# Hybrid encoder layer on 8 cores: one FFN conv tap moved to ScalarE and GpSimd, batched halo corrections, and the conv diagonals built on GpSimd

## The chip, the cores and the metric

The kernel runs on all 8 cores of one Trainium2 chip. Each core works on 4096 of the 32768 positions (half of one of the 4 sequences) and needs nothing from the others. The metric is the device time of the slowest core in microseconds (us). Of several runs the median counts, and runs of two kernels are compared on the same chip.

## The reference

The layer is a mixer followed by a gated FFN, both behind an RMS norm. What matters here is cut from it:

```python
def reference(x, ...):
    y = rms_norm(h, mix_norm_g[l])
    z = einsum("bsd,de->bse", y, w_in[l]) + b_in[l]          # 1024 -> 2048
    out_a = conformer_conv_group(a_val, a_gate, ...)         # 31-tap causal depthwise conv, LN, silu
    out_b = gmlp_spatial_group(b_u, b_v, ...)                # 128-frame blocks
    h = h + einsum("bse,ed->bsd", concat([out_a, out_b]), w_out[l])
    y2 = rms_norm(h, ffn_norm_g[l])
    up = einsum("bsd,df->bsf", y2, w_up[l])                  # 1024 -> 2 x 2816
    up = causal_dwconv(up, conv_f_w[l], conv_f_b[l])         # 3 taps over positions
    gate, val = up[..., :2816], up[..., 2816:]
    h = h + einsum("bsf,fd->bsd", silu(gate) * val, w_down[l])
    return rms_norm(h, final_norm_g)
```

The three taps of the FFN conv multiply u[t], u[t-1] and u[t-2], each channel with weights of its own. At the left edge of a tile the last two columns of the tile before are needed; they are called the halo here.

## The kernel before

**Tiles.** Channels lie on the 128 partitions, positions along the free dimension. A core has one halo tile of 128 positions (tile 0, which passes through the mixer alone) and eight tiles of 512 (1 to 8). The residual of a tile stays in `xbuf[ti % 2]`, 8 chunks of 128 channels.

**Order of the work.** `_Prog.op` (line 63) records each operation for one engine with the keys that it reads and writes, and works out the semaphore waits; each engine then runs its own list in the order of the program. A list `plan` (from line 638) sets that order: tile 0's and tile 1's mixer, then for each tile the 17 slots of its FFN, with the mixer stages of the next tile put behind slots 5 to 15 by `SLOT_MAP` (line 656). Behind slots 0 and 1 stand the final norm, the store of the tile before and the load of the next x (lines 664 to 673). Slots 0 to 10 are the up projection, one ring unit of two pairs each; slots 11 to 16 are the down projection. The last tile has no mixer stages between its slots.

**Weights.** 23 units of 1 MB pass through 4 ring slots in SBUF (`issue_load`, line 309). The first time a unit is loaded by a DMA from the GpSimd queue, which converts it to bf16, and SyncE stores it to scratch (`scr`); later loads come from scratch over SyncE. `need(u)` (line 330) issues the loads of the next units ahead of a unit's own work, so in tile 1 the four w_up DMAs of a unit stand in GpSimd's queue between the products of two units.

**A pair.** `s_pair` (line 536) makes a gate chunk and a value chunk of 128 channels: 16 matmuls into two PSUM banks (line 546); in tile 1 also 16 small ones for the halo columns, which ScalarE copies to `uh` (lines 547 to 554). ScalarE evicts both banks with tap 2 and the bias (lines 559 to 562). VectorE copies the last two columns of each bank to `uh` for the next tile (lines 563 to 567), and then, gate first and value second, adds tap 1 (511 columns) and tap 0 (510 columns) from PSUM, and corrects the first two columns from the halo in two small instructions (lines 568 to 581). ScalarE takes the Silu of the gate in place (line 582), GpSimd multiplies gate and value into `g` (line 583). `acc` exists twice, for even and odd pairs.

**The diagonals.** The 31-tap conv of the mixer runs on TensorE as 31 matmuls a chunk with diagonal weights (`s_conv`, line 425). Their 124 diagonal matrices are built once, on VectorE, ahead of everything but the masking of the spatial weights (lines 276 to 278). The first user is tile 0's conv. Helpers in the profile: L130 is an activation, L134 a tensor_tensor, L138 a scalar_tensor_tensor, L142 a tensor_scalar, L146 a copy, L169 a matmul, L175 a DMA.

```python
P.op("act", _ACT(out=ag[:, 0:T], in_=ag[:, 0:T], func=AF.Silu), reads=[AK + (0,)], writes=[AK + (0,)])
P.op("pool", _TT(out=g[:, jj, 0:T], in0=ag[:, 0:T], in1=av[:, 0:T], op=ALU.mult),
     reads=[AK + (0,), AK + (1,)], writes=[("g", jj)])
```

Of the kernel before, what the change touches and what calls it, by code (L numbers as in the profile page):

```python
# [6 lines left out]
F32 = mybir.dt.float32  # L7
# [9 lines left out]
TT = 512  # L17
# [163 lines left out]
def build_nc(nt=NT):  # L181
# [29 lines left out]
    with ExitStack() as es:  # L211
# [18 lines left out]
        uh = [sb(f"uh{i}", [128, NFC, 2, 2], F32) for i in range(2)]  # L230
        yh = sb("yh", [128, KD, 2], BF16)
# [44 lines left out]
        for i in range(124):  # L276
            P.op("dve", _TS(out=diag[:, i, :], in0=ident[:], scalar1=vcol(C_CAW + i), scalar2=None, op0=ALU.mult),
                 reads=["ident", "vecs"], writes=[("diag", i // 31)])
# [99 lines left out]
        def mixer_stages(ti, T, is_halo):  # L378
# [46 lines left out]
            def s_conv(ch):  # L425
                def f():
                    b = next_bank(hold=True)
                    st["conv_banks"][ch] = b
                    P.op("pe", _MM([(psb[b][:, 0:T], diag[:, ch * 31 + tap, :], a[:, ch, tap:tap + T], tap == 0, tap == 30)
                                    for tap in range(31)]),  # L430
                         reads=[("a", ch), ("diag", ch)], writes=[PS(b)])
                return f
# [96 lines left out]
        def ffn_slots(ti, T, first, last_tile):  # L529
# [6 lines left out]
            def s_pair(j, pr):  # L536
                def f():
# [9 lines left out]
                    if first:  # L547
# [7 lines left out]
                    ag, av = acc[jj % 2]  # L555
                    AK = ("acc", jj % 2)
                    cw = lambda tap, v: vcol(C_CFW + tap * 44 + v * NFC + jj)
                    cb = lambda v: vcol(C_CFB + v * NFC + jj)
                    P.op("act", _ACT(out=ag[:, 0:T], in_=psb[bg][:, 0:T], func=AF.Identity, bias=cb(0), scale=cw(2, 0)),
                         reads=[PS(bg), "vecs"], writes=[AK + (0,)])  # L560
                    P.op("act", _ACT(out=av[:, 0:T], in_=psb[bv][:, 0:T], func=AF.Identity, bias=cb(1), scale=cw(2, 1)),
                         reads=[PS(bv), "vecs"], writes=[AK + (1,)])
                    if not last_tile:
                        P.op("dve", _CP(out=uh[nxt][:, jj, 0, :], in_=psb[bg][:, T - 2:T]),
                             reads=[PS(bg), AK + (0,)], writes=[("uh", nxt, jj)])
                        P.op("dve", _CP(out=uh[nxt][:, jj, 1, :], in_=psb[bv][:, T - 2:T]),
                             reads=[PS(bv), AK + (1,), ("uh", nxt, jj)], writes=[("uh", nxt, jj)])
                    for v, (ab, pb) in enumerate(((ag, bg), (av, bv))):
                        K = AK + (v,)
                        P.op("dve", _STT(out=ab[:, 1:T], in0=psb[pb][:, 0:T - 1], scalar=cw(1, v), in1=ab[:, 1:T],  # L570
                                         op0=ALU.mult, op1=ALU.add),
                             reads=[PS(pb), "vecs", K], writes=[K])
                        P.op("dve", _STT(out=ab[:, 2:T], in0=psb[pb][:, 0:T - 2], scalar=cw(0, v), in1=ab[:, 2:T],
                                         op0=ALU.mult, op1=ALU.add),
                             reads=[PS(pb), "vecs", K], writes=[K])
                        P.op("dve", _STT(out=ab[:, 0:2], in0=uh[cur][:, jj, v, :], scalar=cw(0, v), in1=ab[:, 0:2],
                                         op0=ALU.mult, op1=ALU.add),
                             reads=[("uh", cur, jj), "vecs", K], writes=[K])
                        P.op("dve", _STT(out=ab[:, 0:1], in0=uh[cur][:, jj, v, 1:2], scalar=cw(1, v), in1=ab[:, 0:1],
                                         op0=ALU.mult, op1=ALU.add),  # L580
                             reads=[("uh", cur, jj), "vecs", K], writes=[K])
# [4 lines left out]

            def s_unit(j):
                f0, f1 = s_pair(j, 0), s_pair(j, 1)

                def f():  # L590
                    f0()
                    f1()
# [53 lines left out]
        for ti in (0, 1):  # L646
            _, c0, T, is_halo = tiles_sched[ti]
            plan += rms_stages(ti, T, C_G1, "y1")
            plan += mixer_stages(ti, T, is_halo)
# [112 lines left out]
```

How the kernel before makes its waits and increments, by code:

```python
            def body(eng):  # L105
                for waits, fn, semname, inc in self.streams[engname]:
                    for sn, v in waits:
                        eng.wait_ge(sems[sn], v)
                    if fn is None:
                        continue
                    instrs = fn(eng)
                    if not inc:
                        continue
                    if not isinstance(instrs, (list, tuple)):
                        instrs = [instrs]
                    per = inc // len(instrs)
                    assert per * len(instrs) == inc
                    for ins in instrs:
                        ins.then_inc(sems[semname], per)
```

## Time and profile before

| | |
|---|---|
| median of 3 runs | 2153.48 us (2153.3 to 2270.78) |
| the profiled execution | 2153.99 us |
| its span, slowest core | 2152.4 us (cores: 2137.1 to 2152.4) |
| TensorE matmul busy | 1691.3 us, 79% of the span |
| VectorE busy | 1216.7 us, 57% |
| ScalarE busy | 801.7 us, 37% |
| GpSimd busy | 278.1 us, 13% |
| one middle tile | about 251 us |

PE is TensorE, PEld its weight load, DVE VectorE, ACT ScalarE, POOL GpSimd, SP SyncE (SPq its DMA issues). Times are us from the start of the span. A row of the timeline gives the start, the time from the first start to the last end of the instructions in it, engine, helper line, operation, out<-in with shapes, and the count; in brackets stand the idle time of the engine before it and what released it. "Engine" shares are averages over stages of different kinds, so a stage has to be read by its own rows.

### The profile page before, as it was taken

What the parts mean: (1) busy time and instruction counts of PE and PEld (TensorE: products, weight loads), DVE (VectorE), ACT (ScalarE), POOL (GpSimd) and SP (SyncE); (2) the same over time, 40 slices, a digit from 0 to 9 for tenths busy, and PEclk for the clock granted to TensorE, in tenths of its full rate; (3) what the DMA queues carried; (4) which work ended last, traced back from release to release, by engine and by line L of the source; (5) the groups of instructions that cost most, each with busy time, mean ns of one, the idle gap of its engine ahead of it and who ended that gap; (6) DMA issues with size and microseconds to landing.
All of it is one profiled execution on the core that took longest, in us unless ns stands there. A gap on an engine that the chain in (4) does not pass through costs nothing.

```text
span 2152.4 us, 24722 instructions; the slowest of 8 cores (2137.1 to 2152.4 us)
## 1 busy us (share of the span) xinstructions
PE 1691.3 (79%) x7940; PEld 755.9 (35%) x7940; DVE 1216.7 (57%) x2738; ACT 801.7 (37%) x1206; POOL 278.1 (13%) x238
## 2 busy tenths in 40 slices
PE   0486779797797978879697977979788886979876
PEld 0432334343343433433243423434334332434332
DVE  5434574537754476635755467544866357553781
ACT  0422344324433344323533244333453235432541
POOL 1010342101200021100200012000210002000220
PEclk9887899898898988989898988989889898989998
DMA  9661899473321352222531343213421225213422
GB/s 201 176 141 35 111 176 166 127 178 130 141 98 59 137 176 99 78 94 83 200 114 51 132 132 135 99 59 137 176 106 71 98 96 198 100 57 137 153 101 78
DMA packets 103760, 260.38 MB, mean 121 GB/s; under 512 B 49360, under 2 KB 62544, under 8 KB 79312
## 3 DMA queue, kind: packets, MB, share of 16 engines
q1 hardware_dynamic: 45904, 235.21, 31.2%
q0 software_dynamic: 57728, 23.60, 9.9%
q8 instruction: 64, 1.05, 0.2%
q14 instruction: 64, 0.52, 0.1%
HBM read 241.48 MB, written 40.89 MB: 131 GB/s over the span
## 4 chain that ended last, share of the span: by engine, by line
PE 49%; DVE 25%; ACT 14%; issue 7%; DMA 3%; DVEq 1%; ACTq 0%; SPq 0%
PE ps L169 49%; DVE acc L138 11%; ACT acc L130 6%; ACT mx L130 4%; DVE st_t L134 2%; DVE y L138 2%; DMA ring<-scr 2%; DVE xb L138 2%; DVE cu L134 2%; DVE diag L142 2%; ACT L130 2%; DVE mx L134 1%; ACT st_r L130 1%; DMA outT<-xb 1%; DVE uh L146 1%
## 5 line engine op out<-in xcount | busy, mean ns | idle before, releaser
L169 PE MATMUL ps<-y,ring 128*128 128x512 bf16 (+1 forms) x3680 | 850.7, 394 | 204.2 <-DVE acc L138 63.9
L169 PEld LDWEIGHTS ps<-y,ring 128*128 128x128 bf16 x3680 | 368.4, 102 | 677.3 <-issue 303.5
L138 DVE SCALAR_TENSOR_TENSOR acc<-ps,vecs_s,acc 128x511 f32<-128x511 f32 x704 | 524.9, 746 | 46.3 <-ACT acc L130 6.6
L134 POOL TENSOR_TENSOR g<-acc 128x512 bf16<-128x512 f32 x176 | 223.4, 1269 | 1569.5 <-DVE acc L138 1275.0
L169 PE MATMUL ps<-g,ring 128*128 128x512 bf16 x1408 | 328.5, 395 | 84.6 <-ACT y L130 79.5
L130 ACT ACTIVATE acc<-ps,vecs_s 128x512 f32<-128x512 f32 x352 | 253.1, 769 | 216.7 <-PE ps L169 216.7
L130 ACT ACT_TABLE_LOAD x111 | 142.4, 1283 | 393.7 <-DVE acc L138 167.3
L130 ACT ACTIVATE acc<-acc 128x512 f32<-128x512 f32 x176 | 111.2, 632 | 345.4 <-DVE acc L138 344.9
L169 PEld LDWEIGHTS ps<-g,ring 128*128 128x128 bf16 x1408 | 141.6, 101 | 264.7 <-issue 111.2
L169 PE MATMUL ps<-a,diag 128*128 128x512 bf16 (+1 forms) x1116 | 227.0, 363 | 1.6 <-DVE acc L138 1.6
L138 DVE SCALAR_TENSOR_TENSOR acc<-uh,vecs_s,acc 128x2 f32<-128x2 f32 x704 | 155.2, 220 | 76.0 <-DVE acc L138 3.7
L134 DVE TENSOR_TENSOR xb<-xb,ps 128x512 f32<-128x512 f32 (+1 forms) x136 | 85.4, 661 | 180.0 <-PE ps L169 180.0
L130 ACT ACTIVATE mx<-xb 128x512 bf16<-128x512 f32 (+1 forms) x208 | 106.3, 592 | 203.7 <-PE ps L169 172.1
L169 PE MATMUL ps<-mx,ring 128*128 128x512 bf16 (+1 forms) x576 | 133.7, 398 | 47.1 <-ACT mx L130 47.1
L146 DVE COPY uh<-ps 128x2 f32<-128x2 f32 x308 | 48.6, 158 | 207.8 <-ACT acc L130 195.2
L138 DVE SCALAR_TENSOR_TENSOR y<-xb,vecs_s,st_r 128x512 bf16<-128x512 f32 (+1 forms) x144 | 90.6, 702 | 105.8 <-ACT st_r L130 105.8
L169 PEld LDWEIGHTS ps<-a,diag 128*128 128x128 bf16 x1116 | 103.6, 97 | 121.0 <-issue 3.9
L169 PE MATMUL ps<-mx,onesm 128*128 128x512 bf16 (+1 forms) x208 | 71.0, 507 | 92.6 <-ACT mx L130 70.6
L169 PEld LDWEIGHTS ps<-mx,ring 128*128 128x128 bf16 x576 | 58.6, 107 | 121.5 <-issue 71.7
L130 ACT ACTIVATE cu<-ps,vecs_s 128x512 f32<-128x512 f32 (+1 forms) x108 | 65.3, 654 | 74.6 <-DVE mx L134 69.0
L169 PEld LDWEIGHTS ps<-mx,onesm 128*128 128x128 bf16 x208 | 23.8, 123 | 132.4 <-issue 123.9
L146 DVE COPY st_mu<-ps 128x512 f32<-128x512 f32 (+1 forms) x9 | 5.8, 647 | 100.5 <-PE ps L169 100.5
(48 smaller groups left out, 716.6 us busy)
## 6 DMA issues: line engine op xcount, KB each, us to landing
ring<-scr SPq DMA_DIRECT2D x167, 1024.0 KB, 4.9
scr<-ring SPq DMA_DIRECT2D x23, 1024.0 KB, 6.8
xb<-xT SPq DMA_DIRECT2D x8, 2048.0 KB, 11.2
outT<-xb SPq DMA_DIRECT2D x8, 2048.0 KB, 7.6
ring<-w_up POOLq DMA_DIRECT2D x44, 256.0 KB, 8.3
ring<-w_in POOLq DMA_DIRECT2D x4, 1024.0 KB, 36.2
ring<-w_down POOLq DMA_DIRECT2D x4, 1024.0 KB, 14.4
ring<-w_out POOLq DMA_DIRECT2D x2, 1024.0 KB, 14.5
```

What stands on the lines that cost most here:

```text
L130: return lambda e: e.activation(**kw)
L134: return lambda e: e.tensor_tensor(**kw)
L138: return lambda e: e.scalar_tensor_tensor(**kw)
L142: return lambda e: e.tensor_scalar(**kw)
L146: return lambda e: e.tensor_copy(**kw)
L169: last = e.matmul(o, l, r, start=st, stop=sp)
```

## The change

One of the two shifted taps (tap 1) leaves VectorE: ScalarE evicts each bank a second time, scaled with tap 1's weights, into a new buffer `bb`, and GpSimd adds that buffer, shifted by one column, to the accumulator. So per pair ScalarE has four evictions in place of two, VectorE two passes over PSUM in place of four, and GpSimd two additions and the product in place of the product alone. The halo corrections of tiles 2 to 8 are worked out for all 44 chunks at once at a tile's start (`s_corr`, four VectorE instructions of 22 x 2 or 22 x 1 columns), and each accumulator then takes one 2-column addition in place of two small instructions. Tile 1 keeps the old corrections. The diagonals are built on GpSimd, as a stage between tile 0's first and second input product, and each has a key of its own.

```diff
--- before.py
+++ after.py
@@ -228,6 +228,9 @@
         g = sb("g", [128, NFC, TT], BF16)
         acc = [[sb(f"acc{i}{j}", [128, TT], F32) for j in range(2)] for i in range(2)]
         uh = [sb(f"uh{i}", [128, NFC, 2, 2], F32) for i in range(2)]
+        bbuf = [[sb(f"bb{i}{j}", [128, TT], F32) for j in range(2)] for i in range(2)]
+        corr = sb("corr", [128, NFC, 2, 2], F32)
+        ctmp = sb("ctmp", [128, NFC, 2], F32)
         yh = sb("yh", [128, KD, 2], BF16)
         diag = sb("diag", [128, 124, 128], BF16)
         maskT = sb("mask_s", [128, 128], F32)
@@ -273,9 +276,12 @@
         for h in range(8):
             P.op("dve", _TT(out=wsm[:, h, :], in0=wsT[:, h, :], in1=maskT[:], op=ALU.mult),
                  reads=[("vt", 0), ("vt", 1), "maskT"], writes=[("wsm", h)])
-        for i in range(124):
-            P.op("dve", _TS(out=diag[:, i, :], in0=ident[:], scalar1=vcol(C_CAW + i), scalar2=None, op0=ALU.mult),
-                 reads=["ident", "vecs"], writes=[("diag", i // 31)])
+
+        def build_diag():
+            eng = _DBG.get("diag_eng", "pool")
+            for i in range(124):
+                P.op(eng, _TS(out=diag[:, i, :], in0=ident[:], scalar1=vcol(C_CAW + i), scalar2=None, op0=ALU.mult),
+                     reads=["ident", "vecs"], writes=[("diag", i)])
 
         in_cols = {0: 512, 1: 0, 2: 1024, 3: 1536}
         dn_groups = [(0, 8), (8, 8), (16, 6)]
@@ -428,7 +434,7 @@
                     st["conv_banks"][ch] = b
                     P.op("pe", _MM([(psb[b][:, 0:T], diag[:, ch * 31 + tap, :], a[:, ch, tap:tap + T], tap == 0, tap == 30)
                                     for tap in range(31)]),
-                         reads=[("a", ch), ("diag", ch)], writes=[PS(b)])
+                         reads=[("a", ch)] + [("diag", ch * 31 + tap) for tap in range(31)], writes=[PS(b)])
                 return f
 
             def s_vln():
@@ -553,41 +559,61 @@
                                          func=AF.Identity, bias=0.0, scale=vcol(C_HM)),
                              reads=[PS(bh), "vecs"], writes=[("uh", cur, jj)])
                     ag, av = acc[jj % 2]
+                    bbg, bbv = bbuf[jj % 2]
                     AK = ("acc", jj % 2)
+                    BK = ("bb", jj % 2)
                     cw = lambda tap, v: vcol(C_CFW + tap * 44 + v * NFC + jj)
                     cb = lambda v: vcol(C_CFB + v * NFC + jj)
-                    P.op("act", _ACT(out=ag[:, 0:T], in_=psb[bg][:, 0:T], func=AF.Identity, bias=cb(0), scale=cw(2, 0)),
-                         reads=[PS(bg), "vecs"], writes=[AK + (0,)])
-                    P.op("act", _ACT(out=av[:, 0:T], in_=psb[bv][:, 0:T], func=AF.Identity, bias=cb(1), scale=cw(2, 1)),
-                         reads=[PS(bv), "vecs"], writes=[AK + (1,)])
-                    if not last_tile:
-                        P.op("dve", _CP(out=uh[nxt][:, jj, 0, :], in_=psb[bg][:, T - 2:T]),
-                             reads=[PS(bg), AK + (0,)], writes=[("uh", nxt, jj)])
-                        P.op("dve", _CP(out=uh[nxt][:, jj, 1, :], in_=psb[bv][:, T - 2:T]),
-                             reads=[PS(bv), AK + (1,), ("uh", nxt, jj)], writes=[("uh", nxt, jj)])
-                    for v, (ab, pb) in enumerate(((ag, bg), (av, bv))):
+                    for v, (ab, bb, pb) in enumerate(((ag, bbg, bg), (av, bbv, bv))):
+                        P.op("act", _ACT(out=ab[:, 0:T], in_=psb[pb][:, 0:T], func=AF.Identity, bias=cb(v), scale=cw(2, v)),
+                             reads=[PS(pb), "vecs"], writes=[AK + (v,)])
+                        P.op("act", _ACT(out=bb[:, 0:T], in_=psb[pb][:, 0:T], func=AF.Identity, bias=0.0, scale=cw(1, v)),
+                             reads=[PS(pb), "vecs"], writes=[BK + (v,)])
+                    for v, (ab, bb, pb) in enumerate(((ag, bbg, bg), (av, bbv, bv))):
                         K = AK + (v,)
-                        P.op("dve", _STT(out=ab[:, 1:T], in0=psb[pb][:, 0:T - 1], scalar=cw(1, v), in1=ab[:, 1:T],
-                                         op0=ALU.mult, op1=ALU.add),
-                             reads=[PS(pb), "vecs", K], writes=[K])
+                        if not last_tile:
+                            P.op("dve", _CP(out=uh[nxt][:, jj, v, :], in_=psb[pb][:, T - 2:T]),
+                                 reads=[PS(pb), K, BK + (v,)],
+                                 writes=[("uh", nxt, jj, v)] + ([("uh", nxt, jj)] if ti == 2 else []))
                         P.op("dve", _STT(out=ab[:, 2:T], in0=psb[pb][:, 0:T - 2], scalar=cw(0, v), in1=ab[:, 2:T],
                                          op0=ALU.mult, op1=ALU.add),
-                             reads=[PS(pb), "vecs", K], writes=[K])
-                        P.op("dve", _STT(out=ab[:, 0:2], in0=uh[cur][:, jj, v, :], scalar=cw(0, v), in1=ab[:, 0:2],
-                                         op0=ALU.mult, op1=ALU.add),
-                             reads=[("uh", cur, jj), "vecs", K], writes=[K])
-                        P.op("dve", _STT(out=ab[:, 0:1], in0=uh[cur][:, jj, v, 1:2], scalar=cw(1, v), in1=ab[:, 0:1],
-                                         op0=ALU.mult, op1=ALU.add),
-                             reads=[("uh", cur, jj), "vecs", K], writes=[K])
+                             reads=[PS(pb), "vecs", K, BK + (v,)], writes=[K])
+                        if first:
+                            P.op("dve", _STT(out=ab[:, 0:2], in0=uh[cur][:, jj, v, :], scalar=cw(0, v), in1=ab[:, 0:2],
+                                             op0=ALU.mult, op1=ALU.add),
+                                 reads=[("uh", cur, jj), "vecs", K], writes=[K])
+                            P.op("dve", _STT(out=ab[:, 0:1], in0=uh[cur][:, jj, v, 1:2], scalar=cw(1, v), in1=ab[:, 0:1],
+                                             op0=ALU.mult, op1=ALU.add),
+                                 reads=[("uh", cur, jj), "vecs", K], writes=[K])
+                        else:
+                            P.op("dve", _TT(out=ab[:, 0:2], in0=ab[:, 0:2], in1=corr[:, jj, v, :], op=ALU.add),
+                                 reads=["corr", K], writes=[K])
+                        P.op("pool", _TT(out=ab[:, 1:T], in0=ab[:, 1:T], in1=bb[:, 0:T - 1], op=ALU.add),
+                             reads=[K, BK + (v,)], writes=[K])
                     P.op("act", _ACT(out=ag[:, 0:T], in_=ag[:, 0:T], func=AF.Silu), reads=[AK + (0,)], writes=[AK + (0,)])
                     P.op("pool", _TT(out=g[:, jj, 0:T], in0=ag[:, 0:T], in1=av[:, 0:T], op=ALU.mult),
                          reads=[AK + (0,), AK + (1,)], writes=[("g", jj)])
                 return f
 
+            def s_corr():
+                w0v = vecs[:, C_CFW:C_CFW + 44].rearrange("p (v j) -> p j v", v=2)
+                w1v = vecs[:, C_CFW + 44:C_CFW + 88].rearrange("p (v j) -> p j v", v=2)
+                uk = [("uh", cur, jj, v) for jj in range(NFC) for v in range(2)]
+                P.op("dve", _TT(out=corr[:, :, :, 0], in0=uh[cur][:, :, :, 0], in1=w0v, op=ALU.mult),
+                     reads=uk + ["vecs"], writes=["corr"])
+                P.op("dve", _TT(out=ctmp[:], in0=uh[cur][:, :, :, 1], in1=w1v, op=ALU.mult),
+                     reads=uk + ["vecs"], writes=["ctmp"])
+                P.op("dve", _TT(out=corr[:, :, :, 0], in0=corr[:, :, :, 0], in1=ctmp[:], op=ALU.add),
+                     reads=["corr", "ctmp"], writes=["corr"])
+                P.op("dve", _TT(out=corr[:, :, :, 1], in0=uh[cur][:, :, :, 1], in1=w0v, op=ALU.mult),
+                     reads=uk + ["vecs", "corr"], writes=["corr"])
+
             def s_unit(j):
                 f0, f1 = s_pair(j, 0), s_pair(j, 1)
 
                 def f():
+                    if j == 0 and not first:
+                        s_corr()
                     f0()
                     f1()
                 return f
@@ -646,7 +672,10 @@
         for ti in (0, 1):
             _, c0, T, is_halo = tiles_sched[ti]
             plan += rms_stages(ti, T, C_G1, "y1")
-            plan += mixer_stages(ti, T, is_halo)
+            ms = mixer_stages(ti, T, is_halo)
+            if ti == 0:
+                ms.insert(1, (build_diag, None))
+            plan += ms
             plan += rms_stages(ti, T, C_G2, "y2")
             if is_halo:
                 plan.append((lambda T=T: P.op("dve", _CP(out=yh[:], in_=y[:, :, T - 2:T]),
```

## Rows read from the trace of the kernel before

**Rows 1.** Chain of waits, tile 2 (start us, us, what): ring load, matmul stretch

```profile
525.97 15.88 DMA ring<-scr
...
578.21 67.13 PE ps L169 x301
```

**Rows 2.** Busy us by engine in a window (window, length, then each engine)

```profile
486.00:578.20 92.20, 62.88 (x257) 26.28 (x255) 66.36 (x158) 45.27 (x68) 17.74 (x14) 0.86 0.40 141
```

**Rows 3.** Timeline, pair 2 of tile 2, VectorE idle ahead of it

```profile
500.56 1.43 ACT L130 ACTIVATE acc<-ps,vecs_s 128x512 f32<-128x512 f32 x2
...
502.09 0.16 DVE L146 COPY uh<-ps 128x2 f32<-128x2 f32 x1 [0.51 <-ACT acc L130]
502.17 1.59 DVE L138 SCALAR_TENSOR_TENSOR acc<-ps,vecs_s,acc 128x511 f32<-128x511 f32 x2
503.87 0.54 DVE L138 SCALAR_TENSOR_TENSOR acc<-uh,vecs_s,acc 128x2 f32<-128x2 f32 x2
...
504.50 0.63 ACT L130 ACTIVATE acc<-acc 128x512 f32<-128x512 f32 x1 [2.51 <-DVE acc L138]
505.04 1.44 ACT L130 ACTIVATE acc<-ps,vecs_s 128x512 f32<-128x512 f32 x2
```

**Rows 4.** Timeline of ScalarE, tile 2, evictions of two successive pairs

```profile
536.47 1.44 ACT L130 ACTIVATE acc<-ps,vecs_s 128x512 f32<-128x512 f32 x2
...
541.20 1.44 ACT L130 ACTIVATE acc<-ps,vecs_s 128x512 f32<-128x512 f32 x2
```

**Rows 5.** Timeline, end of the mixer's matmuls in tile 2

```profile
655.32 2.19 PE L169 MATMUL ps<-wsm,vlnz 128*128 128x128 bf16 x32
...
657.33 1.47 DVE L134 TENSOR_TENSOR st_t<-ps,bs_s 128x128 f32<-128x128 f32 x4
...
669.02 9.68 PE L169 MATMUL ps<-g,ring 128*128 128x512 bf16 x32 [11.51 <-ACT y L130]
```

**Rows 6.** Timeline, one turn in tile 8, no mixer work

```profile
2061.62 1.44 ACT L130 ACTIVATE acc<-ps,vecs_s 128x512 f32<-128x512 f32 x2
2062.61 0.55 DVE L138 SCALAR_TENSOR_TENSOR acc<-uh,vecs_s,acc 128x2 f32<-128x2 f32 x2
...
2063.30 1.27 POOL L134 TENSOR_TENSOR g<-acc 128x512 bf16<-128x512 f32 x1 [3.05 <-DVE acc L138]
...
2065.94 1.44 ACT L130 ACTIVATE acc<-ps,vecs_s 128x512 f32<-128x512 f32 x2
```

**Rows 7.** Timeline, tile 1: evictions of pairs 2 and 11, one w_up issue

```profile
250.49 0.25 ACT L130 ACTIVATE uh<-ps,vecs_s 128x4 f32<-128x4 f32 x1
250.64 1.44 ACT L130 ACTIVATE acc<-ps,vecs_s 128x512 f32<-128x512 f32 x2
...
253.38 3.58 POOL L175 DMA_DIRECT2D ring<-w_up  x4
...
293.74 1.44 ACT L130 ACTIVATE acc<-ps,vecs_s 128x512 f32<-128x512 f32 x2
```

**Rows 8.** Timeline of the start: identity, fourth weight unit's store, TensorE in tile 0

```profile
12.13 1.71 DVE L134 TENSOR_TENSOR wsm<-vt,mask_s 128x128 bf16<-128x128 f32 x8 [10.66 <-DMA ident_s<-ident]
...
59.20 0.32 SPq L175 DMA_DIRECT2D scr<-ring  x1
...
64.34 8.29 PE L169 MATMUL ps<-y,ring 128*128 128x128 bf16 x96 [43.16 <-DVE y L138]
...
74.20 7.14 PE L169 MATMUL ps<-a,diag 128*128 128x128 bf16 x124
```

**Rows 9.** GpSimd's groups, shapes apart (busy us, mean ns | idle before)

```profile
L154 POOL MEMSET vlnz<- 128x4096 bf16 x1 | 3.5, 3511 | 0.4 <-POOLq L184 0.4
```

**Rows 10.** Timeline, tile 2: a VectorE scaling beside a GpSimd product

```profile
637.11 1.27 POOL L134 TENSOR_TENSOR g<-acc 128x512 bf16<-128x512 f32 x1 [4.50 <-DVE acc L138]
...
637.55 1.11 DVE L142 TENSOR_SCALAR vt<-vt,bag,rsb 128x512 f32<-128x512 f32 x1 [0.58 <-ACT rsb L130]
...
640.24 0.54 DVE L142 TENSOR_SCALAR vt<-vt,bag,rsb 128x512 f32<-128x512 f32 x1
```

## The prediction

> **What bounds the kernel now.** I read the views in this order: the chain of waits of one middle tile, the busy times of its first stretch, and then the timeline pair by pair. The tile that begins at 482 us stands for tiles 2 to 7. From 578.21 its chain is 67 us of matmuls in one piece [rows 1]: there TensorE is the bound, and a faster VectorE can give nothing. Ahead of that, in the units without mixer work between them, TensorE is busy for 62.88 of 92.20 us and VectorE for 66.36 [rows 2], so something else sets the pace. The reader should look for a loop there, because no engine is full.
>
> The loop runs through ScalarE's queue. A pair's code puts two evictions and then the Silu into that queue, and the Silu waits for the gate accumulator. The next pair's evictions stand behind it. With VectorE idle one turn is [rows 3]: evictions at 500.56, second halo copy at 502.09, the tap pass at 502.17, two tap passes 1.59, two corrections of 0.54 from 503.87, Silu at 504.50, next evictions at 505.04. That is 3.94 to the Silu and 4.48 for the turn. In steady state, with the value half of the pair before still on VectorE, it is 541.20 - 536.47 = 4.73 [rows 4]. At 67.13/301 = 0.22 a matmul [rows 1] a pair's 16 take 3.6, so TensorE waits. One stretch is not the loop's: the chain has a 15.88 us ring load from 525.97 [rows 1], behind the store of the tile before and the load of the next x; pair 10 starts when that lands, whatever pairs 5 to 9 did.
>
> **The pair in tiles 2 to 8.** Per pair VectorE loses two passes of about 0.75 and half of its four corrections; ScalarE gains two evictions, GpSimd two additions. VectorE's total falls by 1.9 us a pair, 340 us over 176 pairs; it counts only where VectorE ends last. So I walk the new loop. The Silu now waits for GpSimd's addition, that for the halo addition, that for the tap pass, that for both evictions of the gate bank. Two evictions back to back and the copy behind them: 1.53 [rows 3]; the tap pass 0.08 after the copy, as now, and 0.75 long (half of 1.59, less the gap); 0.11 to the correction; one correction, 0.22 (half of 0.54; the copy, 0.16, is the floor, and two would be the ceiling). GpSimd starts 0.14 after VectorE ends (2062.61 + 0.55 to 2063.30) and takes 1.27 for 512 elements of two fp32 inputs [rows 6]. For its signal to ScalarE no row exists; I take VectorE's 0.09 (504.41 to 504.50), with 0 and 0.3 as ends. Sum to the Silu: 1.53 + 0.08 + 0.75 + 0.11 + 0.22 + 0.14 + 1.27 + 0.09 = 4.19, and with 0.54 to the next evictions 4.73. The steady turn stays as it is, and a turn that starts with VectorE idle goes from 4.48 to 4.73.
>
> The GpSimd addition is the one size here that no row shows, since its output is fp32. Its ends are the one-input rate of the memset, 3511/4096 = 0.86 ns an element or 0.44 us [rows 9], and, if the wider output counted as strongly as the two inputs, 1.27 x 12/10 bytes = 1.52. I stay with 1.27, the nearest row. The Trainium skill (GPSIMD Engine Reference, 3.1 Elementwise) gives 4497 ns for an fp32 addition of 2048 elements; scaled down that is an estimate of 1.12, by which the sum below would be 12 us lower.
>
> In tiles 2 to 7, pairs 0, 1 and 2 start with VectorE idle, and so do 10 and 12, which follow the ring load and the squares: 5 x 0.25 = +1.25 when the mixer's matmuls begin. Something comes back at their end: the gMLP products begin at 655.32, four of them in 2.19, but VectorE takes up the first only at 657.33, busy with the last pair; after the change it is free, and the first is there by about 656.0. The wait of 11.51 before the down projection hangs on that sequence [rows 5]. That is up to -1.3; I take -0.7. Net +0.6 a tile, +3.5 for six. The four-instruction batch at a tile's start (4 x 0.22, by the corrections) lies in front of the first eviction, with VectorE idle: nothing.
>
> In tile 8 there is no halo copy and no mixer work. A turn is now 4.32 (2061.62 to 2065.94) [rows 6]; the new one is 4.73 - 0.08 = 4.65. Over 19 turns +6.3; the last bank is free 1 to 2 earlier within its turn. I take +5.
>
> **Tile 1.** Here the two old corrections stay (0.54 instead of 0.22), and an extra eviction of the halo columns stands ahead of the others, 0.15 in the queue (250.49 to 250.64). The new turn is 4.73 + 0.32 + 0.15 = 5.20. Now it is (293.74 - 250.64)/9 = 4.79 [rows 7]. Over 13 turns: +5.3. Then there is GpSimd's queue. Four w_up loads of 0.9 each, 3.58 together, stand in it between two units [rows 7]; now only a product waits behind them, and nobody waits for that. After the change the gate addition of the next pair stands there, and ScalarE waits for it. Counted from a pair's evictions: gate addition 3.15 to 4.42, value addition to 6.0, product to 7.3, loads to 10.9, while the next gate addition is wanted at 5.20 + 3.15 = 8.35. So 2.5 to 3.0 is lost, and four such groups fall in the stretch that this loop sets (253 to 285): +11. Later groups stand where TensorE is the bound. Tile 1: +16.
>
> **The diagonals.** On VectorE they keep the halo's y back until TensorE starts at 64.34, after 43.16 of waiting, and its conv starts at 74.20. With them gone the input weights are late next: they land one by one, the fourth just before its store to scratch at 59.20 [rows 8]. Its 8 matmuls take some 1.9, so the conv can start at 61.1: -13. What hides the 124 scalings on GpSimd is this landing. They start at about 12, when VectorE has the identity today [rows 8]. Nothing shows one on GpSimd. Ends: 128 x 0.86 = 0.11 us each [rows 9], or a whole 1.27 [rows 6]. I take 128/512 of the two-input pass, 0.32: 12 + 40 = 52, in time. The cover ends at 0.44 each (the conv's own end, 68, less its last part); at 0.54 the gain is gone. Should VectorE's y be held until GpSimd is through, it comes at 54, the three input products end at 62.5, and 3 of the 13 are lost. The w_out loads that stand behind them in GpSimd's queue go out at 52 to 60, later than TensorE would let them go but earlier than now.
>
> **Sum.** -13 + 16 + 3.5 + 5 = +11.5 on the profiled execution's 2154.0 (span 2152.4), which is 0.5 over the median. Forecast 2165 us: no change that this kernel's measurement can tell (about 2%, 43 us).
>
> **Rivals.** *The short addition.* If GpSimd adds near the memset's rate, the turn is 4.73 - 0.83 = 3.90, near TensorE's own pace. About 8 turns in each of six tiles, 13 in tile 1 and 19 in tile 8 are set by the loop: 80 x 0.83 = 66 off the forecast, 2099. For it: VectorE's relief is real. Against it: two inputs have cost 1.27 in all 176 products.
>
> *GpSimd as the bound (the other side).* Three passes a pair plus some 0.4 between them: from 1.45 each they exceed 4.73, and at 1.7 a pair takes 5.5, 80 x 0.77 = +62, 2227. For it: an fp32 output, and GpSimd in a loop for the first time. Against: 1.52 by bytes would give only 80 x 0.25 = +20.
>
> *Ports.* A VectorE instruction that works beside a GpSimd product can be held: the vt scaling at 637.55 took 1.11 while a product ran from 637.11, and 0.54 alone [rows 10]. With GpSimd's work tripled this meets more instructions. The new halo addition (two SBUF inputs) is wanted at 2.5 into a turn; the product before ends at about 2.4, so a hold of up to 0.3 is possible: 80 x 0.3 = +24, 2189, still within 2%. The Trainium skill (SBUF — State Buffer, Who interferes with whom) says that a VectorE instruction with two SBUF inputs contends with GpSimd's reads and that whoever comes first blocks the other; the row agrees for a scaling, and none shows it for two inputs.
>
> *Slow scalings.* At 0.75 each the conv would end at 107 instead of 81: +26 and the 13 lost, 2204.
>
> *More comes back* around the down projection, 3 to 5 a tile: about 2135.
>
> **How the numbers follow.** Forecast 0.50, ports 0.13, more comes back 0.07: within 2%, 0.70. Short addition 0.12: faster. GpSimd as the bound 0.13, slow scalings 0.05: slower, 0.18. The range 2115 to 2210 leaves out the short addition and the upper half of GpSimd as the bound.
>
> **What would show it.** Right: in tile 2 the evictions still come every 4.7, the Silu now waiting for GpSimd; ScalarE busy about 250 us more and VectorE about 340 less with the span the same; in tile 1 ScalarE waits behind the w_up issues; halo conv near 61. Wrong: turns well under 4.5 or over 5.1 in tile 2, GpSimd additions far from 1.27, TensorE waiting on the diagonals.

## The result, and the profile after

The changed kernel takes 2190.76 us (median of 9 runs, 2189.52 to 2335.1) against 2155.43 of the kernel before beside it: a ratio of 1.0169, 95% interval [1.0158, 1.0181]. It is slower by 35 us: less than 2%, but well outside the uncertainty of this measurement. The forecast was 2165; the time lies inside its range, and the change is a small loss rather than none. Some executions have one die at a lower granted clock and take longer; the times and ratios below are of the others, and where too few of them are left, of a kernel or of the one beside it, no ratio is given.

The page of the kernel after: span, busy time, the chain that ended last, then the groups of GpSimd's additions, of its scalings, and of VectorE's new 2-column additions.

```profile
span 2190.9 us, 24379 instructions; the slowest of 8 cores (2177.6 to 2190.9 us)
PE 1713.2 (78%) x7940; PEld 764.9 (35%) x7940; DVE 901.1 (41%) x1982; ACT 1005.5 (46%) x1558; POOL 796.9 (36%) x714
PE 51%; DVE 14%; ACT 13%; POOL 8%; DMA 7%; issue 5%; DVEq 0%; SPq 0%; ACTq 0%; POOLq 0%
...
L134 POOL TENSOR_TENSOR acc<-acc,bb 128x511 f32<-128x511 f32 x352 | 445.6, 1267 | 1109.1 <-DVE uh L146 974.5 <-DVE acc L134 125.8 <-DVE acc L138 8.7
...
L134 DVE TENSOR_TENSOR acc<-acc,corr 128x2 f32<-128x2 f32 x308 | 77.5, 252 | 32.4 <-DVE acc L138 0.5
L142 POOL TENSOR_SCALAR diag<-ident_s,vecs_s 128x128 bf16<-128x128 f32 x124 | 73.3, 608 | 1.7 <-DMA ident_s<-ident 1.7
```

VectorE is relieved, 1216.7 to 901.1. Of these 316 us some 35 are the diagonals (124 x 0.286, in the kernel before), so the pairs gave about 280 where 340 was predicted. ScalarE is busier by 204 (250 predicted). GpSimd rises by 519, and POOL is now 8% of the chain. No engine is fuller than 78%, and the kernel is slower: the reader should ask which *chain* the relief went into.

To place the loss, both spans are cut at the same matmuls, the first of each tile's up-projection. These are three windows of before and then the same three of after (window, length, then busy us of PE, PEld, DVE, ACT, POOL, and PEclk, the granted TensorE clock as a share of full speed, DMA share, GB/s): the start up to tile 1's input product, tile 1, and tile 2.

```profile
0.00:118.94 118.94, 29.69 (x332) 25.44 (x333) 59.62 (x198) 27.22 (x65) 10.94 (x12) 0.88 0.83 197
234.27:482.40 248.13, 213.84 (x1252) 99.35 (x1253) 138.29 (x312) 93.40 (x152) 57.84 (x56) 0.93 0.79 151
482.40:733.00 250.60, 205.22 (x910) 90.09 (x909) 146.01 (x324) 98.14 (x142) 27.89 (x22) 0.90 0.32 114
...
0.00:128.31 128.31, 38.54 (x333) 31.61 (x333) 25.48 (x74) 27.34 (x65) 84.25 (x136) 0.72 0.77 179
242.92:507.70 264.78, 220.48 (x1253) 100.66 (x1254) 112.55 (x268) 118.88 (x196) 113.32 (x100) 0.89 0.79 141
507.70:760.30 252.60, 206.14 (x909) 90.22 (x908) 109.47 (x240) 123.58 (x186) 83.57 (x66) 0.90 0.34 115
```

| stretch | before | after | difference | predicted |
|---|---|---|---|---|
| up to tile 1's first pair | 234.27 | 242.92 | +8.65 | -13 |
| tile 1 | 248.16 | 264.8 | +16.6 | +16 |
| tiles 2 to 7, each | 250.57 | 252.2 | +1.65, so +9.9 | +0.6, so +3.5 |
| tile 8 and the end | 166.6 | 169.9 | +3.3 | +5 |
| span | 2152.4 | 2190.9 | +38.5 | +11.5 |

**The start.** TensorE's timeline in tile 0 (start, length, instructions; in brackets the idle time before and its releaser):

```profile
58.81 4.76 PE L169 MATMUL ps<-a,diag 128*128 128x128 bf16 x62
67.28 2.89 PE L169 MATMUL ps<-a,diag 128*128 128x128 bf16 x31 [3.71 <-POOL diag L142]
85.22 3.41 PE L169 MATMUL ps<-a,diag 128*128 128x128 bf16 x31 [15.05 <-POOL diag L142]
...
104.78 3.57 PE L169 MATMUL ps<-mx,ring 128*128 128x128 bf16 x32 [0.99 <-DMA ring<-w_out]
```

The conv starts at 58.81, 15 earlier than before [rows 8], and then waits twice for GpSimd, 3.71 and 15.05 us. So the conv, which ended at 81.3 before, ends at 88.6: 7.3 of the 8.65. Of these, 1.6 are the clock's: the last 31 matmuls, behind 15.05 us of idle time, take 3.41 at a granted clock of 0.52 (from 85.2 to 88.6, the level of 1.2 GHz), where all 124 took 7.14 at 1.00 before (64.3 to 81.4, 2.4 GHz). The w_out loads, behind the scalings in GpSimd's queue, are late too, by 0.99.

**A steady turn.** ScalarE, VectorE and GpSimd in tile 2 of after, from one pair's first eviction to the next pair's:

```profile
553.45 0.76 ACT L130 ACTIVATE acc<-ps,vecs_s 128x512 f32<-128x512 f32 x1
554.12 0.68 ACT L130 ACTIVATE bb<-ps,vecs_s 128x512 f32<-128x512 f32 x1
554.39 1.27 POOL L134 TENSOR_TENSOR g<-acc 128x512 bf16<-128x512 f32 x1
554.68 0.78 ACT L130 ACTIVATE acc<-ps,vecs_s 128x512 f32<-128x512 f32 x1
554.89 0.16 DVE L146 COPY uh<-ps 128x2 f32<-128x2 f32 x1 [2.06 <-ACT bb L130]
555.16 0.75 DVE L138 SCALAR_TENSOR_TENSOR acc<-ps,vecs_s,acc 128x510 f32<-128x510 f32 x1
...
556.01 0.16 DVE L134 TENSOR_TENSOR acc<-acc,corr 128x2 f32<-128x2 f32 x1
...
556.32 1.27 POOL L134 TENSOR_TENSOR acc<-acc,bb 128x511 f32<-128x511 f32 x1 [0.66 <-DVE uh L146]
...
557.26 0.34 DVE L134 TENSOR_TENSOR acc<-acc,corr 128x2 f32<-128x2 f32 x1
557.68 0.63 ACT L130 ACTIVATE acc<-acc 128x512 f32<-128x512 f32 x1 [1.63 <-POOL acc L134]
...
558.21 0.76 ACT L130 ACTIVATE acc<-ps,vecs_s 128x512 f32<-128x512 f32 x1
```

Follow one accumulator: eviction, second eviction, VectorE's copy and tap pass, its 2-column addition, GpSimd's addition, the Silu, then the next eviction, 558.21 - 553.45 = 4.76. It was 4.73 before [rows 4]. Every engine idles in it; the Silu waits 1.63 for GpSimd where it waited 2.51 for VectorE [rows 3].

**Tile 1.** The same queues where a group of w_up loads falls:

```profile
264.31 3.58 POOL L175 DMA_DIRECT2D ring<-w_up  x4
267.87 2.53 POOL L134 TENSOR_TENSOR acc<-acc,bb 128x511 f32<-128x511 f32 x2
269.29 0.63 ACT L130 ACTIVATE acc<-acc 128x512 f32<-128x512 f32 x1 [4.70 <-POOL acc L134]
```

The gate addition starts the moment the issues end, and ScalarE stands 4.70 us for it. From the third pair on, turns alternate between 7.98 and 5.30, four times; before, they were 4.72.

### The profile page after: what moved, and what is told of

Same layout as the page of the kernel before. It is cut to its first block, busy times and chain, and to the rows that moved or that the text cites. A ratio compares the mean times of both kernels' runs of the same rounds, so it can differ in the third digit from the quotient of the medians.

```text
span 2190.9 us, 24379 instructions; the slowest of 8 cores (2177.6 to 2190.9 us)
## 1 busy us (share of the span) xinstructions
PE 1713.2 (78%) x7940; PEld 764.9 (35%) x7940; DVE 901.1 (41%) x1982; ACT 1005.5 (46%) x1558; POOL 796.9 (36%) x714
## 4 chain that ended last, share of the span: by engine, by line
PE 51%; DVE 14%; ACT 13%; POOL 8%; DMA 7%; issue 5%; DVEq 0%; SPq 0%; ACTq 0%; POOLq 0%
PE ps L169 51%; POOL acc L134 5%; DMA ring<-scr 4%; ACT mx L130 4%; POOL diag L142 3%; DVE acc L138 3%; ACT acc L130 3%; DVE st_t L134 2%; DMA outT<-xb 2%; ACT bb L130 2%; DVE y L138 2%; DVE xb L138 2%; DVE cu L134 2%; ACT L130 2%; DVE mx L134 1%
## 5 line engine op out<-in xcount | busy, mean ns | idle before, releaser
L169 PE MATMUL ps<-y,ring 128*128 128x512 bf16 (+1 forms) x3680 | 866.8, 399 | 189.9 <-DMA ring<-scr 57.6
L134 POOL TENSOR_TENSOR acc<-acc,bb 128x511 f32<-128x511 f32 x352 | 445.6, 1267 | 1109.1 <-DVE uh L146 974.5
L169 PEld LDWEIGHTS ps<-y,ring 128*128 128x128 bf16 x3680 | 373.2, 104 | 674.8 <-issue 308.5
L169 PE MATMUL ps<-g,ring 128*128 128x512 bf16 x1408 | 324.0, 391 | 83.2 <-ACT y L130 77.8
L130 ACT ACTIVATE acc<-ps,vecs_s 128x512 f32<-128x512 f32 x352 | 272.4, 774 | 211.9 <-PE ps L169 211.9
L138 DVE SCALAR_TENSOR_TENSOR acc<-ps,vecs_s,acc 128x510 f32<-128x510 f32 x352 | 263.4, 748 | 87.7 <-ACT bb L130 54.5
L130 ACT ACTIVATE bb<-ps,vecs_s 128x512 f32<-128x512 f32 x352 | 242.1, 688 | 0.0
L169 PE MATMUL ps<-mx,ring 128*128 128x512 bf16 (+1 forms) x576 | 139.0, 411 | 48.1 <-ACT mx L130 47.1
L169 PEld LDWEIGHTS ps<-a,diag 128*128 128x128 bf16 x1116 | 106.7, 100 | 138.2 <-issue 20.3
L134 DVE TENSOR_TENSOR acc<-acc,corr 128x2 f32<-128x2 f32 x308 | 77.5, 252 | 32.4 <-DVE acc L138 0.5
## 6 DMA issues: line engine op xcount, KB each, us to landing
xb<-xT SPq DMA_DIRECT2D x8, 2048.0 KB, 12.4
```

Source lines behind the costliest of these rows:

```text
L130: return lambda e: e.activation(**kw)
L134: return lambda e: e.tensor_tensor(**kw)
L138: return lambda e: e.scalar_tensor_tensor(**kw)
L169: last = e.matmul(o, l, r, start=st, stop=sp)
```

## The experiments

Theory: the loss is three things, GpSimd's time for the scalings (start), the w_up issues ahead of its additions (tile 1), and a loop through ScalarE's queue whose length the change leaves as it was (tiles 2 to 8). Rivals: the second engine's contention with VectorE, and the transfers of the start.

### The diagonals, three ways

Back on VectorE, with the keys of the change; run twice.

```diff
-            eng = _DBG.get("diag_eng", "pool")
+            eng = "dve"
...
-            if ti == 0:
-                ms.insert(1, (build_diag, None))
...
+        build_diag()
```

> The changed kernel with the 124 diagonals built on VectorE again, ahead of the plan; everything else as changed. Theory (each term stands by itself: 590 ns a scaling on GpSimd makes tile 0's conv late): tile 1's FFN begins some 8.7 us earlier than in the changed kernel, near 234, and the time is 2191 - 9 = 2182, 1.2 to 1.3% over the kernel before. Rival (the loss sits in the FFN pairs and the late conv is hidden by something else): 2188 to 2191.

> The changed kernel with the diagonals back on VectorE at the start, their own keys kept; nothing else. The first run of this kernel showed its halo conv at 59 to 64. Theory (the start lost 8.65 by GpSimd's 0.59 a scaling and can gain the 12 that the kernel before gained by the keys alone): 2190 - 8.65 - 12 = 2170. Rival (a part of it is waited for later): 2180 or more.

The first gave no usable time (2188.62 at the lowest), but its conv began at 59 to 64, by core; the second took 2170.93 (2167.64 to 2181.39), ratio 1.0082 [1.0053, 1.0111]. That is 20 us from the changed kernel (19 by the two ratios), where the first expectation had 8.65. So moving the scalings back gains more than undoing: tile 1's up projection starts at 223.91 in the second run's profile, 19.0 earlier than after the change and 10.4 earlier than in the kernel before, on VectorE itself. The reason is in the key. With one key for 31 diagonals each scaling writes the key of the one ahead of it and so waits on VectorE's own semaphore until that one is done; with a key for each, none does. The kernel before with that edit alone:

```diff
-                 reads=["ident", "vecs"], writes=[("diag", i // 31)])
+                 reads=["ident", "vecs"], writes=[("diag", i)])
...
-                         reads=[("a", ch), ("diag", ch)], writes=[PS(b)])
+                         reads=[("a", ch)] + [("diag", ch * 31 + tap) for tap in range(31)], writes=[PS(b)])
```

> The kernel before with one edit: each diagonal has a key of its own, so that a scaling does not wait for the one ahead of it; they stay on VectorE at the start. Theory: a scaling then takes 0.2 instead of 0.39, the 124 end 23 us earlier, and the halo conv starts when the input weights are there, 11 to 13 us earlier: 2141. Rival (the pitch is VectorE's own and the change's gain would need another engine): 2153.

Measured 2140.66 (2139.55 to 2142.38), ratio 0.9941 [0.9925, 0.9957]. Its timeline:

```profile
12.33 24.37 DVE L142 TENSOR_SCALAR diag<-ident_s,vecs_s 128x128 bf16<-128x128 f32 x124
...
56.72 3.57 PE L169 MATMUL ps<-ring,y 128*128 128x512 bf16 x8 [9.40 <-DMA ring<-w_in]
...
60.08 8.06 PE L169 MATMUL ps<-a,diag 128*128 128x128 bf16 x124
```

The 124 take 24.37 us, 0.197 each; before, the first began at 13.8 and the last at 61.8, 0.39 each, although one scaling lasts 0.286 in both. What the -13 was to come from is there: the input weights are late next, and the conv starts at 60.08 on the slowest core (60.1 to 65.6 over the eight, 70.9 to 74.2 before). GpSimd was not needed for it.

Is the 0.59 of GpSimd a price per column or per instruction? Four wide products in place of 124 scalings, still on GpSimd:

```diff
-            for i in range(124):
-                P.op(eng, _TS(out=diag[:, i, :], in0=ident[:], scalar1=vcol(C_CAW + i), scalar2=None, op0=ALU.mult),
...
+            for c in range(4):
+                P.op(eng, _TT(out=diag[:, c * 31:(c + 1) * 31, :],
+                              in0=ident[:].unsqueeze(1).broadcast_to([128, 31, 128]),
+                              in1=vecs[:, C_CAW + c * 31:C_CAW + (c + 1) * 31].unsqueeze(2).broadcast_to([128, 31, 128]),
+                              op=ALU.mult),
```

> The changed kernel with the diagonals built on GpSimd in 4 products of 31 x 128 columns (identity times weight, both spread by their access patterns) in place of 124 scalings of 128 columns. Theory (what made a scaling cost 590 ns is paid per instruction, and per column GpSimd goes at the 2.48 ns of its two-input product): 4 x 9.8 = 39 us, done near 51, the conv waits for the fourth weight unit alone, tile 1's FFN begins near 221, and the time is 2191 - 22 = 2169. Rival (the cost is per column, 590/128 = 4.6 ns): 4 x 18.3 = 73 us, nothing changes, 2191, or worse, since the conv of the first chunk waits for a whole block.

```profile
11.31 27.40 POOL L134 TENSOR_TENSOR diag<-ident_s,vecs_s 128x3968 bf16<-128x3968 f32 x4 [1.26 <-DMA ident_s<-ident]
...
64.37 5.85 PE L169 MATMUL ps<-a,diag 128*128 128x128 bf16 x101
```

27.40 us in place of 73.3, though two inputs are read now; the kernel took 2170.4 to 2174.7, as with VectorE, though on another chip. At this rate 128 columns are 27.40/124 = 0.22, so of the 0.59 some 0.37 goes with the instruction (an estimate, since the operation differs).

### Tile 1's conv as before

```diff
+                    if first:
+                        P.op("act", _ACT(out=ag[:, 0:T], in_=psb[bg][:, 0:T], func=AF.Identity, bias=cb(0), scale=cw(2, 0)),
...
+                    else:
```

The branch for tile 1 holds the loop of the kernel before, two evictions and four tap passes on VectorE. Run twice.

> The changed kernel with tile 1 as before (both shifted taps and the corrections on VectorE, two evictions, no GpSimd addition); tiles 2 to 8 and the diagonals as changed. Theory (the longer turn and the w_up loads ahead of the gate addition in GpSimd's queue cost tile 1 its 16.6 us): the FFN of tile 1 takes 248 in place of 264.8, and the time is 2191 - 16.6 = 2174. Rival (tile 1 is late because of its weight loads or its cold start, whoever adds the tap): over 2185.

> The changed kernel with tile 1's conv as in the kernel before, and tiles 2 to 8 and the diagonals as changed; once more beside other kernels of this call. Theory: tile 1 gives back its 16.6 us, 2190 - 16.6 = 2174. Rival (the w_up loads set tile 1, whoever is late in it): 2185 to 2190.

The first took 2174.7; the second 2175.28 (2175.25 to 2180.93), ratio 1.0097 [1.0075, 1.0119]: 0.72% of 2153, 15.5 us, from the changed kernel's 1.0169. In the second run's profile tile 1 takes 244.9 where the changed kernel's takes 264.8, and its turns are 4.72 again. (The start, which the edit leaves alone, is 14.7 longer in that profile, so the stage is read there and not the total.) Where GpSimd has nothing but the product behind the w_up issues, nobody waits for them. The run takes away the longer turn and the wait behind the issues together; what each costs is read from the turns of 5.30 and 7.98 above.

### The Silu behind the next pair's evictions

The loop goes round because the Silu, which waits for the end of the chain, stands in ScalarE's queue ahead of the next pair's evictions. This edit holds Silu and product back until those are issued. It takes a third accumulator pair; to make room, the corrections and some small statistics share scratch buffers, and the identity and the mask lie in the new pair until they are used.

```diff
-        acc = [[sb(f"acc{i}{j}", [128, TT], F32) for j in range(2)] for i in range(2)]
+        acc = [[sb(f"acc{i}{j}", [128, TT], F32) for j in range(2)] for i in range(3)]
...
+                    flush()
+
+                    def finish():
+                        P.op("act", _ACT(out=ag[:, 0:T], in_=ag[:, 0:T], func=AF.Silu), reads=[AK + (0,)], writes=[AK + (0,)])
+                        P.op("pool", _TT(out=g[:, jj, 0:T], in0=ag[:, 0:T], in1=av[:, 0:T], op=ALU.mult),
+                             reads=[AK + (0,), AK + (1,)], writes=[("g", jj)])
+                    late.append(finish)
```

> The changed kernel with the Silu and the product of a pair put behind the evictions, the VectorE work and the GpSimd additions of the next pair (a third accumulator buffer makes that possible; a few small buffers share memory). No instruction is added or taken away. Theory (the pace of the pairs is a loop of waits through ScalarE's queue, no engine is full): the turn of 4.76 falls to what GpSimd needs for three passes, 3 x 1.41 = 4.2 to 4.3, so 0.5 less in some 80 turns, and the time is 2191 - 20 to 40 = 2150 to 2170. Rival (GpSimd or the evictions set the pace already, the order does not matter): 2185 to 2195.

It took 2077.53 and 2080.25, by the times some 112 under the changed kernel: far more than expected. Tile 8 of this run, the gate evictions on ScalarE, and GpSimd:

```profile
1999.28 2.50 POOL L134 TENSOR_TENSOR acc<-acc,bb 128x511 f32<-128x511 f32 x2
1999.42 0.78 ACT L130 ACTIVATE acc<-ps,vecs_s 128x512 f32<-128x512 f32 x1 [0.96 <-POOL g L134]
...
2001.73 1.27 POOL L134 TENSOR_TENSOR g<-acc 128x512 bf16<-128x512 f32 x1
...
2003.10 0.78 ACT L130 ACTIVATE acc<-ps,vecs_s 128x512 f32<-128x512 f32 x1 [0.55 <-POOL g L134]
...
2007.19 0.78 ACT L130 ACTIVATE acc<-ps,vecs_s 128x512 f32<-128x512 f32 x1 [0.97 <-POOL g L134]
```

Turns of 3.68 and 4.09, 3.88 in the mean, three GpSimd passes of 1.27 one behind the other: an engine is the bound now, not a chain. What I had left out when I expected so little is the rest of ScalarE's queue: the norms' squares, the table loads and the mixer's evictions stood behind the waiting Silu as well. After the change, eight squares start 14.5 us into tile 2, behind two waits for GpSimd, 1.62 ahead of a table load and 1.63 ahead of a Silu; here they start 11.6 into it, and nothing ahead of them in the tile waited for GpSimd. By the starts of the gate evictions, the first five turns of tile 2 add to 25.3 us here and to 37.3 after the change.

The same edit in the kernel before tells whether the loop was there already:

> The kernel before, with only the order of ScalarE's queue changed as in the run before it: Silu and product of a pair go out after the next pair's evictions. Theory (the change swapped one limit for another): in the kernel before a steady turn is full of VectorE, two copies, four tap passes and four corrections, 0.3 + 3.2 + 1.1 = 4.6 of the 4.73; so the later Silu gives little, 0 to 20 us, 2135 to 2153, and the turn in tile 2 stays over 4.6. Rival (the order of ScalarE's queue was the whole limit before as well): turns near 4.0, some 80 us less, 2075.

Measured 2094.46 (2093.72 to 2097.74), ratio 0.9724 [0.9703, 0.9745]: 58 us, between the two. VectorE in tile 2:

```profile
524.25 1.59 DVE L138 SCALAR_TENSOR_TENSOR acc<-ps,vecs_s,acc 128x511 f32<-128x511 f32 x2
525.94 0.54 DVE L138 SCALAR_TENSOR_TENSOR acc<-uh,vecs_s,acc 128x2 f32<-128x2 f32 x2
526.40 1.59 DVE L138 SCALAR_TENSOR_TENSOR acc<-ps,vecs_s,acc 128x511 f32<-128x511 f32 x2
...
528.10 0.54 DVE L138 SCALAR_TENSOR_TENSOR acc<-uh,vecs_s,acc 128x2 f32<-128x2 f32 x2
528.56 0.15 DVE L146 COPY uh<-ps 128x2 f32<-128x2 f32 x1
...
528.88 0.16 DVE L146 COPY uh<-ps 128x2 f32<-128x2 f32 x1 [0.17 <-DVE uh L146]
528.96 0.74 DVE L138 SCALAR_TENSOR_TENSOR acc<-ps,vecs_s,acc 128x511 f32<-128x511 f32 x1
```

The steady turn stays, 528.96 - 524.25 = 4.71, with VectorE at work for 1.59 + 0.54 + 1.59 + 0.54 + 0.15 + 0.16 = 4.57: there the theory holds, VectorE is full. But few turns are steady. The first five of tile 2 fall from 36.4 to 21.4, and the five behind the ring load from 35.4 to 20.3; part of it comes back as waits for the ring load and for TensorE. So the expectation of at most 20 us was too small for the same reason as the one above it.

### All repairs together

With and without the new division of the tap work:

> The kernel before with both repairs (Silu and product of a pair after the next pair's evictions, a key for each diagonal), without the new division of the tap work. Theory (the two repairs touch different stretches, and the division of the work is worth what it takes from VectorE's full turns, 4.72, once ScalarE's queue no longer waits): 2096 - 12 = 2084, some 20 us above the changed kernel with the same repairs (2063 to 2068). Rival (the division of the work gives nothing even then): 2065.

> The changed kernel with both repairs: the diagonals on VectorE with their own keys, and Silu and product of a pair after the next pair's evictions. Theory (the two losses lie one after the other and add up): 2078 less some 20 = 2057, the tiles as in the run with the late Silu alone and the halo conv near 61. Rival (what the start gains is waited for later, at the w_out or w_up loads): 2070 to 2080.

The kernel before with both took 2085.02 (2081.58 to 2088.86), as its theory had it; the changed kernel with both 2067.33 (2062.91 to 2068.37), 10 over its theory. With the runs further up this makes a square in which every kernel has the diagonals on VectorE with keys of their own, as ratios to the kernel before, each measured on one chip:

| | tap work as before | tap work as changed | the change of the tap work |
|---|---|---|---|
| Silu in its old place | 0.9941 [0.9925, 0.9957] | 1.0082 [1.0053, 1.0111] | +1.41%, +30 us |
| Silu late | 0.967 [0.9651, 0.969] | 0.9595 [0.9576, 0.9614] | -0.75%, -16 us |

This settles what the new division is worth: it costs 30 us (about half of it in tile 1, by the run with tile 1 as before) while the Silu stands ahead of the evictions, and gains 16 once it doesn't. The division here is the tap's move and the batched corrections together; no run parts them. The gain of the diagonals in the changed kernel, 20 us alone, is about 12 beside the late Silu (from 2078 and 2080 to 2063 to 2068, by the times on two chips). The rest is waited for again, at the ring load ahead of pair 10: in the profiles of the two kernels the turn that holds it takes 12.4, 12.7, 11.4 and 9.1 in tiles 4 to 7 with the keys on VectorE, and 9.2, 8.6, 8.1 and 7.6 without. The chain of waits of this kernel in tile 2 has that load behind the store:

```profile
500.39 6.88 DMA outT<-xb
507.76 15.38 DMA ring<-scr
523.28 7.91 PE ps L169 x26
```

Then two attempts at the new bound. First GpSimd's third pass, by giving the value half's addition to VectorE:

```diff
-                        P.op("pool", _TT(out=ab[:, 1:T], in0=ab[:, 1:T], in1=bb[:, 0:T - 1], op=ALU.add),
+                        P.op("pool" if v == 0 else "dve", _TT(out=ab[:, 1:T], in0=ab[:, 1:T], in1=bb[:, 0:T - 1], op=ALU.add),
```

> The same, with the addition of the value half on VectorE instead of GpSimd. Theory: with the late Silu a turn is GpSimd's three passes, 3 x 1.27 + 0.08 = 3.89 in tile 8; with two passes it is ScalarE's five, 0.78 + 0.68 + 0.78 + 0.70 + 0.65 = 3.59, or TensorE's 3.54. Some 100 turns by 0.25 = 25 us less, 2032. Rival (VectorE is held by GpSimd's passes, or ScalarE is late for another reason): no change against the kernel without it, 2057.

2065.96 (2060.87 to 2083.61), ratio 0.9608 [0.9558, 0.9658]: nothing gained, the rival. In tile 8 of it:

```profile
2011.81 1.27 POOL L134 TENSOR_TENSOR g<-acc 128x512 bf16<-128x512 f32 x1
...
2011.98 1.65 DVE L134 TENSOR_TENSOR acc<-acc,bb 128x511 f32<-128x511 f32 x1
```

VectorE's addition has a median of 1.65 over 176, and takes 0.69 in the 26 that no GpSimd pass overlaps: beside a GpSimd product it is held, and it ends 0.55 after the product does. A turn is 4.11, and VectorE's five instructions fill 1.65 + 0.73 + 0.16 + 0.75 + 0.63 = 3.92 of it, so VectorE has taken the place of GpSimd's passes.

Second, the ring load, by moving the store and the x load two units back:

```diff
-                inter[1].append((store_out(ti - 1, pc0, pT), None))
+                inter.setdefault(3, []).append((store_out(ti - 1, pc0, pT), None))
                 if ti + 1 <= NT_:
-                    inter[1].append(lx(ti + 1))
+                    inter[3].append(lx(ti + 1))
```

> The changed kernel with both repairs, and one more edit: the store of the tile before and the load of the next x go out two units later, behind the ring loads that TensorE wants at pair 10. Theory (that ring load, 15.4 us behind them in tile 2, is what tiles 2 to 7 wait for now; the turn there is 8 to 12 us where 4 would do): 5 to 7 us in each of six tiles, 2065 - 35 = 2030. Rival (the x load then lands late for the norm of the next tile, which is wanted from the fifth unit on): 2065 or more.

It took 2022.65 and 2022.7 in two of its five runs (the others 2129.17 to 2205.13; with two there is no interval). A middle tile takes 232 to 234 where the kernel without this edit needs 239 to 242, and in tile 2 the waits for the store and the ring load are gone from the chain; the matmuls in one piece start at 550.12, 79.2 into the tile, where they started at 555.70, 87.0 into it:

```profile
523.50 0.95 issue
524.45 1.28 POOL acc L134
525.73 1.24 POOL g L134
527.06 0.78 ACT acc L130
...
550.12 69.88 PE ps L169 x315
```

It is the fastest of this study, about 130 under the kernel before.

## Why the prediction was wrong

**The step that failed** is one term, "128/512 of the two-input pass, 0.32" for a scaling on GpSimd. It measured 0.59 (73.3 us over 124), because, by the estimate from the wide products, some 0.37 of it goes with the instruction and not with the columns. The text had named the point where the gain is gone, 0.54, and the mechanism beyond it: by that, at 0.59 the last diagonal comes at 12 + 124 x 0.59 = 85, and TensorE's last conv group starts at 85.22. So the mechanism of this step was right and the size of the term wrong, and it came out +8.65 for -13: 21.65 of the 27 us by which the sum fell short. The scaling of the ends was the error of method: both rows (a memset of 4096 columns, a product of 512) were wide instructions, and neither could show what a short one costs. The price of being wrong stood beside the choice, and with ends of 0.11 and 1.27 around a break-even of 0.54 the middle was no safe value. The prediction also took the diagonals' time on VectorE, 0.39 each, as given; a key for each shows that the -13 needed no other engine. And it held a change under 2% to be one that this kernel's measurement cannot tell: the interval is 0.12% to either side, and the 35 us stand clear of it.

**Tiles 2 to 7** came out at +1.65 each for +0.6. The turn was right: 4.76 for 4.73, GpSimd's addition 1.27 for 1.27, its signal 0.09. (The Trainium skill, GPSIMD Engine Reference, 3.1 Elementwise, from which the estimate of 1.12 was scaled, is short of that: the row has 1.267.) The term that comes back was right, -0.77 for -0.7, and TensorE waits 11.07 ahead of the down projection where it waited 11.51 [rows 5]:

```profile
696.44 3.78 PE L169 MATMUL ps<-g,ring 128*128 128x512 bf16 x10 [11.07 <-ACT y L130]
```

Short was the count of turns: 5 were reckoned to start with VectorE idle, but the turns among the mixer's pieces and the last ones lose too, and the steady ones 0.03 each; from the first to the last gate eviction a tile grew by 2.42, not 1.25. The rivals, priced by about 8 turns a tile, are short in the same way: the late Silu took 12.0 us from the first five turns of tile 2 and 12.2 from the five behind the ring load.

**Tile 1** was right, +16.6 for +16: a turn of 5.30 for 5.20, and 2.67 for each group of w_up issues for 2.5 to 3.0. From the first to the last gate eviction it grew by 18.5; the first came 1.36 later into the tile, whose first 7 us have a granted clock of 0.50 and then 0.64 (242.9 to 246, to 250) where it was 0.50 and then 0.93 (234.3 to 237, to 240), and 3.3 came back behind the last. **Tile 8** was right in kind: a turn of 4.50 for 4.65, since without copies the tap pass starts 1.44 after the first eviction and the correction takes 0.16; 2.0 came back behind the last eviction.

**The rivals.** The short addition and GpSimd as the bound both fell with the 1.27. Slow scalings is the case that came, at 0.59 and not at 0.75, and with it the sign named for a wrong forecast: TensorE waits on the diagonals, 3.71 and 15.05. More coming back, 3 to 5 a tile, fell with the 0.77. The ports rival gave 2189, nearly the time measured, but not by its mechanism: it put the hold on the gate's halo addition, which took 0.16 in the steady turn; only the value half's was held, 0.34, and it is not in the loop. A time that fits is no proof of a cause; here the table by stretches tells the two apart.

## What to carry to other kernels

Ask first whether an engine or a chain sets the pace. If a chain does, moving work to idle engines only changes whose name stands in the wait; what helps is to take the waiting instruction out of the way in its in-order queue, and only then does the division of the work pay. Price a short instruction from a short one: if the trace has none on that engine, carry the whole range to the point where the sign turns. And an instruction that others wait for does not go into a queue that also issues loads.

## What had not been expected of the hardware

GpSimd's scaling of 128 x 128 took 0.59 us each, and 31 of these as one product 6.85. On VectorE, 124 independent scalings of 0.286 came every 0.197 when none waited for another, and every 0.39 when each waited on the one ahead: a wait inside one engine's own queue doubled their time. And a VectorE addition of two SBUF inputs, 0.69 alone, took 1.65 beside a GpSimd product. The Trainium skill (SBUF — State Buffer, Who interferes with whom) says that VectorE and GpSimd lock a shared port pair against each other; this trace agrees, with 0.16 to 0.34 for the 2-column addition, which ended as GpSimd's pass did, and 0.69 to 1.65 for the wide one.
